# Wider moving operand in a row compression, and a 15-row matmul padded to 128 rows

## The diff under test

The two halves of the compression weight (taps j and j + 16) become one moving operand of 256 columns, so 16 matmuls a side take the place of 32. The tile of compressed V values and the probabilities' slice are cleared by GpSimd, and the output matmul of the compressed keys takes all 128 rows, of which 113 are zero. The sample rows keep 15 rows.

```diff
-    vCP = at("vCP", "S", [NCMP, NKV * HD])
+    vCP = at("vCP", "S", [P, NKV * HD])
...
-        V.tensor_copy(vCP[:, :], ps[0:NCMP, 5, :]).then_inc(kc_made, 1)
+        V.tensor_copy(vCP[0:NCMP, :], ps[0:NCMP, 5, :]).then_inc(kc_made, 1)
...
         pool.wait_ge(tile_made, P_WO + TOFF)
         G.memset(bias_n[:, :, :], NEG)
+        G.memset(vCP[:, :], 0.0)
+        pool.wait_ge(crow_sum, 1)
+        pool.wait_ge(trow_out, 16)
+        G.memset(pT[:, :, 768:1024], 0.0)
         G.memset(biasC[:, :, :, :], NEG).then_inc(mask_set, 1)
...
-            for j in range(CB):
-                rows = kvT[:, c * NKV:(c + 1) * NKV, :].rearrange("p h t -> p (h t)")[:, j % CS:j % CS + NROW * CS - CS + 1:CS]
-                last = M(ps[0:NROW, 2 + c, P * (j // CS):P * (j // CS) + P], rows, w1[:, j, :],
-                         start=(j % CS == 0), stop=(j % CS == CS - 1))
+            halves = w1[:, :, :].rearrange("p (a j) f -> p a j f", a=2)
+            for j in range(CS):
+                rows = kvT[:, c * NKV:(c + 1) * NKV, :].rearrange("p h t -> p (h t)")[:, j:j + NROW * CS - CS + 1:CS]
+                last = M(ps[0:NROW, 2 + c, 0:2 * P], rows, halves[:, :, j, :], start=(j == 0), stop=(j == CS - 1))
...
-                M(O, vCP[:, v], p[0:NCMP, 768:1024], start=False, stop=False)
+                M(O, vCP[:, v], p[:, 768:1024], start=False, stop=False)
```

More of the change, by code:

```diff
@@ L203, in build @@
     gP = at("gP", "S", [P, 2, 3 * NH])
-    vC = (sub0[0:NCMP, :, :].rearrange("p n s -> p (n s)"), vCP[:, :])
+    vC = (sub0[0:NCMP, :, :].rearrange("p n s -> p (n s)"), vCP[0:NCMP, :])
     oN = at("oN", "S", [P, P])
```

## The computation

```python
def _compress(raw, cmp_pos, cmp_w1, cmp_b1, cmp_w2):          # raw: 256 rows, 2 (K, V), 4 heads, 128
    sub = raw.reshape(B, n_sub, 16, 2, 4, 128)                # 16 sub-blocks of 16 rows
    first  = einsum('bnjche,cjef->bnchf', sub + pe[:16], cmp_w1[:, :16])
    second = einsum('bnjche,cjef->bnchf', sub + pe[16:], cmp_w1[:, 16:])
    hid = gelu(first[:, :-1] + second[:, 1:] + cmp_b1)        # 15 compressed blocks
    return einsum('bnchf,cfe->bnche', hid, cmp_w2)

o_c = softmax(q @ k_c + bias) @ v_c                           # 15 compressed keys per head
o   = g0 * o_c + g1 * o_selected + g2 * o_window              # 16 query heads, 4 key/value heads
```

## Where the time went without the edit

| What | Value |
|---|---|
| median time of three runs | 2725.09 us |
| span of the profiled execution | 2721.9 us |
| TensorE matmul busy | 97% of the span |
| share of the chain that ended last: PE / DVE | 92% / 5% |
| granted clock, 1401.3 to 1418.2 us / 1440 to 1540 / 1540 to 1635 | 1.00 / 0.98 / 0.96 |
| one step of the prompt heads (a head's scores start at 1484.41, the next at 1489.16) | 4.75 us |
| idle of the weight loads L1416 and L1417, releaser "issue" | 5.3 us each, 16 times |

### Profiler output for the unedited kernel

How to read it: one execution, slowest core, us unless ns; L and a number is a source line. 1 busy time by engine, 2 the same in 40 slices (tenths; PEclk the granted TensorE clock), 3 DMA queues, 4 the chain that set the end, 5 groups by cost and what they waited for, 6 DMA issues and landing times.

```text
span 2721.9 us, 44692 instructions
## 1 busy us (share of the span) xinstructions
PE 2634.8 (97%) x17578; PEld 2534.1 (93%) x17578; DVE 1237.9 (45%) x1342; ACT 953.8 (35%) x1127; POOL 286.7 (11%) x314
## 2 busy tenths in 40 slices
PE   8899999999999999899999999899999999999996
PEld 6799999999999999799996669799999999999996
DVE  6654444444444444635337323644444444444445
ACT  3344334324333333323216323344234334323332
POOL 2520000000000001200003101310000000000012
PEclk9899999999999999999999999999999999999998
DMA  6524444444444444244460424334444444444443
GB/s 242 186 80 154 151 157 154 140 164 158 148 153 161 149 150 159 97 147 146 154 245 16 139 96 153 108 124 154 149 159 154 151 157 154 138 159 165 141 154 113
DMA packets 77587, 400.16 MB, mean 147 GB/s; under 512 B 8188, under 2 KB 18812, under 8 KB 46050
## 3 DMA queue, kind: packets, MB, share of 16 engines
q1 hardware_dynamic: 76962, 390.06, 42.0%
q0 software_dynamic: 576, 9.47, 1.0%
HBM read 391.80 MB, written 15.82 MB: 150 GB/s over the span
## 4 chain that ended last, share of the span: by engine, by line
PE 92%; DVE 5%; SPq 1%; issue 1%; ACT 1%; DMA 0%; POOL 0%; DVEq 0%; ACTq 0%
PE ps L1129 27%; PE ps L1130 27%; PE ps L1131 27%; DVE y L670 1%; PE ps L1429 1%; PE ps L1366 1%; PE ps L1196 1%; PE ps L1285 1%; PE ps L1153 1%; DVE w_lo L648 1%; DVE winB L709 1%; PE ps L1358 0%; DVE winA L709 0%; DVE x_lo L662 0%; PE ps L1431 0%
## 5 line engine op out<-in xcount | busy, mean ns | idle before, releaser
L1129 PE MATMUL ps<-x_hi,w_hi 128*128 128x320 f32 x3696 | 1142.6, 309 | 1.9 <-DVE w_lo L648 1.0
L1131 PE MATMUL ps<-x_hi,w_lo 128*128 128x320 f32 x3696 | 1142.1, 309 | 0.0
L1130 PE MATMUL ps<-x_lo,w_hi 128*128 128x320 f32 x3696 | 1142.1, 309 | 0.0
L648 DVE TENSOR_TENSOR w_lo<-w_raw,w_hi 128x2048 fp32r<-128x2048 f32 (+1 forms) x365 | 753.3, 2064 | 647.2 <-ACT w_hi L438 647.0
L438 ACT CAST w_hi<-w_raw 128x2048 fp32r<-128x2048 f32 (+1 forms) x365 | 624.7, 1711 | 533.8 <-PE ps L1131 498.2
L1129 PEld LDWEIGHTS ps<-x_hi,w_hi 128*128 128x128 f32 x3696 | 693.7, 188 | 2.4 <-issue 2.4
L1130 PEld LDWEIGHTS ps<-x_lo,w_hi 128*128 128x128 f32 x3696 | 693.7, 188 | 0.0
L1131 PEld LDWEIGHTS ps<-x_hi,w_lo 128*128 128x128 f32 x3696 | 693.7, 188 | 0.0
L1129 PE MATMUL ps<-hid_hi,w_hi 128*128 128x320 f32 x1408 | 435.1, 309 | 0.0
L1130 PE MATMUL ps<-hid_lo,w_hi 128*128 128x320 f32 x1408 | 435.1, 309 | 0.0
L1131 PE MATMUL ps<-hid_hi,w_lo 128*128 128x320 f32 x1408 | 435.1, 309 | 0.0
(11 more groups left out here) (222 smaller groups left out, 1624.0 us busy)
## 6 DMA issues: line engine op xcount, KB each, us to landing
w_raw<-w_in_dram SPq DMA_DIRECT2D x176, 1024.0 KB, 4.9
w_raw<-w_out_dram SPq DMA_DIRECT2D x128, 704.0 KB, 4.0
w_raw<-w_kv_dram SPq DMA_DIRECT2D x24, 1024.0 KB, 4.8
w_raw<-w_q_dram SPq DMA_DIRECT2D x17, 1024.0 KB, 4.8
w_raw<-w_o_dram SPq DMA_DIRECT2D x16, 1024.0 KB, 4.9
win_out_dram<-win_kv_dram POOLq DMA_DIRECT2D x8, 992.0 KB, 5.5
rowsK<-cmp_data_dram SPq DMA_DIRECT2D x16, 256.0 KB, 9.2
w_raw<-w_pool_dram SPq DMA_DIRECT2D x4, 1024.0 KB, 7.4
```

Source lines behind the costliest of these rows:

```text
L648: V.tensor_tensor(w_lo[:, slot, 0:width], w_raw[:, slot, 0:width], w_hi[:, slot, 0:width].bitcast(F32), ALU.subtract).then_inc(lo_made, 1)
L1129: M(out, wh, xh[:, k, :], start=(k == 0), stop=False)
L1130: M(out, wh, xl[:, k, :], start=False, stop=False)
L1131: last = M(out, wl, xh[:, k, :], start=False, stop=(k == kt - 1))
```

## Expected

TensorE was taken to bound the kernel from the compression to the last prompt head, clock near full. Savings of 2.9 us in the compression and 5.0 in the heads sum to 7.9 us: 2717.2 us, range 2713.8 to 2721.0.

## On the chip

New time over old: 0.9972, so close to no change.

The changed kernel takes 2716.31 us (median of 7 runs, 2713.54 to 2718.33); the kernel before, run beside it, takes 2721.73 us (7 runs, 2720.95 to 2725.57). The ratio is 0.9972, 95% interval 0.9962 to 0.9983: faster by 0.28%, 7.6 us, with 4.6 to 10.3 us inside the interval. The difference of the two medians is 5.4 us.

What follows compares the result with a forecast made beforehand.

Steps and rivals of the forecast that it cites:

- The compression: Compression of the prompt rows on TensorE: 64 passes of 256 columns take 13.9 us where 128 took 16.84, saving 2.9 us.
- The pauses of 0.39 us a head: Surpluses of the 15-row matmul and its follower in each prompt head: gone with 128 rows, 6.2 us over 16 heads.
- The way through GpSimd: Scores to probabilities in prompt heads: latency of 4.55 us limits the step to 4.46, so 12 heads save 0.29 us each.
- The clock: TensorE's granted clock along the chain from the compression to the last prompt head: taken as near full.
- a way to slower: Prompt heads: TensorE's waits on GpSimd halve the clock for three heads' work, 13 us less 7.9 gained, 2730 us; slower 0.03.
- The memsets: Clearing on GpSimd, some 20 us before the results are needed: costs nothing.

## Review

### Why the prediction was right, and which of its steps missed

The kernel got 7.6 us faster by the ratio (4.6 to 10.3), 5.4 by the medians; forecast were 7.9 us and 2717.2 us against 2716.31 measured. That the time fits so closely is in part luck: the forecast took its 7.9 us off 2725.09 us, and beside the changed kernel the kernel before took 2721.73.

The main cause is twofold, and each part was shown alone. With the wide compression alone TensorE's compression stretch took 13.81 us in place of 16.84, and among runs of the same mean granted clock (0.986) the kernel took 2722.1 us where the kernel before took 2724.9. With the padding alone the kernel took 2719.13 us beside 2723.68, and a step of the prompt heads (the scores of one head, the transposes and the outputs of earlier ones) 4.55 us in place of 4.75. Together the stretches give 3.0 + 3.9 = 6.9 us.

- **The compression was forecast to save 2.9 us by running 64 passes of 256 columns at 0.217 us: right.** It saved 3.03 us in the trace of every kernel that had it, at 0.216 us a pass. The reason, which the forecast left open, is the step in the weight load: with adjacent rows in place of every 16th the 128-column passes took 13.97 us without widening, and the profile showed the load at 147 ns in place of 226. In the changed kernel the strided load shows 204 to 213 ns, less than its pass of 216 ns, so it hides behind the pass. The Trainium skill, page "SBUF — State Buffer", section "Door 1: The DMA port swizzle", says that accesses at full bandwidth need at least two hits in a 16-byte line; 16 float32 elements are 64 bytes, one hit a line. The runs agree, with 226 against 147 ns, for these two steps only.
- **The pauses of 0.39 us a head were forecast to go with 128 rows: right; their reason, a weight load that can't be made ahead across a change of row count: too wide.** With 32 and 64 rows the padded matmul and its follower kept 0.62 and 0.42 us, with 96 and 128 rows they took 0.43 and 0.22, though 96 is a change of row count too. That the load isn't made ahead at 15 rows does show: in the kernel before it starts together with its matmul, both at 1487.98 us, and each of the two surpluses, about 0.2 us, is near the 0.18 to 0.19 us of one load. The Trainium skill, page "TensorEngine Tiling (Array Packing)", section "Key Properties", says that changing the tiling mode drains TensorE. The same page of the Trainium skill lists modes of 32, 64 and 128 rows in its section "Available Configurations". The run agrees if a matmul of at most 64 rows counts as such a mode: about 0.2 us going in and 0.2 us coming out. Whether a drain or the late load makes the pause is not shown.
- **The way through GpSimd was forecast to set the step at 4.46 us: the mechanism was right, the sum was too small.** The step is 4.55 us. With GpSimd's last pass cut from 1.04 to 0.40 us in the changed kernel it fell to 4.36, TensorE's own work; the same cut in the kernel before left 4.75. The forecast shared two ways over two steps: 4.55 us from VectorE's read of a head's scores to the next step's transposes, and 4.36 us of TensorE's work. The first is 4.49 us to the load of the transposes (1481.60 to 1486.09 in the trace before) and 4.55 to their matmul at 1486.15, with 0.06 us of load in it. What the sum left out is 0.20 us: VectorE reads the next scores only at 1486.35, that much after those transposes begin. With it, (4.55 + 4.36 + 0.20) / 2 = 4.555. Measured with the padding alone, the two ways are 4.49 and 4.62 us, 9.11 us for two steps. So twelve heads gave 0.2 us each, not 0.29, and the heads beside the sample scores 0.39 (steps of 7.37 and 7.42 us fell to 6.98 and 7.03 with the padding alone): 3.9 us, not 5.0.
- **The clock was taken as near full, a fall only as a way to slower, by TensorE's waits on GpSimd in each head: too simple.** Through those waits, from 1449 to 1500 us, the granted clock of the changed kernel is 1.00. But TensorE stands idle for 3.67 us before the first transposes in both kernels, and the clock falls to half (1.2 in place of 2.4 GHz) before that wait ends (granted clock 0.60 from 1443.40 to 1444.10 us before, 0.54 from 1438.00 to 1439.30 us changed). From there to the last output turn the trace before spends 10.2 us at half clock, the changed one 13.7 and the one with the compression alone 17.0. The 7.3 us or so that lie between the first two stretches with the low time taken off shrink to 5.6. That also fits the compression alone, which timed only 1.7 us faster, with an interval of 0.9984 to 1.0003 that holds both zero and the 3.0 us: its runs list a lower clock on average, 0.9858 for 0.9865, and at equal clock it is 2.9 us faster.
- **The memsets were forecast to be free: right.** GpSimd was done by 1409.74 us, the first scores started at 1430.23 and were released by VectorE.

Much of the clock's falls is chance: twenty runs of the kernel before alone list means from 0.984 to 0.988 and take 2721.2 to 2727.15 us. Still open is whether the wide compression also lowers the clock a little by itself; no run varied that alone.

### What to carry to other kernels

When a TensorE pause is removed, look at how close behind the next input arrives. Here the load of the transposes started 0.06 us before it was needed, so half of the gain in twelve heads went to the way through VectorE and GpSimd. Follow that way to all of its engines: GpSimd waited for reciprocals that VectorE made only behind the next head's maxima. Pad a short contraction that stands between full ones until the pauses go (96 rows did as well as 128 here, 64 did not), and lengthen the moving operand where the weight load is strided. A gain of 3 us that a stretch shows clearly can still vanish in the time of a kernel whose clock falls differ by some microseconds from run to run; compare runs of equal mean clock.

### What the runs showed of the hardware

A float32 weight load of 76 columns shows as 226 ns with a step of 16 elements and as 147 ns with adjacent ones, under 128-column passes of 0.132 and 0.109 us. A matmul of 32 or 64 rows between 128-row ones cost 0.39 us over its columns (its own and its follower's surplus together), one of 96 rows nothing. Around the same 3.67 us of idle ahead of the first transposes the clock stood at half for 3.4 us in the trace before and for 6.9 us in the changed kernel's.
